# First expert's down product ahead of the last four chunks of the second gather, in a two-layer transformer block with a mixture of experts

### Which function is being tuned?

```python
experts, gates = route(h_flat, router_w, router_b)      # 2 of 32 for each token
xs = h_pad[slot_tok].reshape(n_blocks, MOE_BLOCK, d)    # tokens gathered by expert
def expert_block(args):
    xb, e = args
    return (jax.nn.silu(xb @ w_gate[e]) * (xb @ w_up[e])) @ w_down[e]
ys = ys * slot_gate[:, None]
return jax.ops.segment_sum(ys, slot_tok, num_segments=n + 1)[:n]
```

### What was edited?

Before, the order on TensorE was: chunks 0 to 3 of the second gather, transposes of expert 0, chunks 4 to 7, down product of expert 0. Now it is: chunks 0 and 1, transposes, chunks 2 and 3, down product, chunks 4 to 7. The PSUM banks of the second gather are given out anew, so that bank 6, which the down product writes, holds chunk 0 alone. ScalarE copies the transposes before it spreads chunk 3.

```diff
         def gather_bank(half, k):
 
-            b = ((5, 6, 7, 3), (6, 7, 3, 2))[half][k % 4]
+            b = ((5, 6, 7, 3, 5, 6, 7, 3), (6, 7, 3, 2, 7, 3, 2, 7))[half][k]
             return PS[:, b, 0:HALF]
@@ TensorE
                 pe.wait_ge(picked_in, 4 * L.l + 4)
-                for k in range(4):
-                    if k == 3:
-                        pe.wait_ge(slots_known, L.l + 1)
+                for k in range(2):
                     second_places(L, k)
                 pe.wait_ge(L.h_ready, 1)
                 transposes(None).then_inc(L.tr_done, 1)
-                for k in range(4, KC):
-                    pe.wait_ge((xs_v, xs_a)[k % 2], (9, 8)[k % 2] * L.l + k // 2 + 3)
+                pe.wait_ge(slots_known, L.l + 1)
+                for k in range(2, 4):
                     second_places(L, k)
                 pe.wait_ge(L.t_ready, 1)
-                pe.wait_ge(xs_v, 9 * L.l + 7)
+                pe.wait_ge(xs_v, 9 * L.l + 5)
                 pe.wait_ge(L.dn_in[L.slot(0)], 16)
                 down(L.slot(0)).then_inc(L.dn_done, 1)
+                pe.wait_ge(xs_a, 8 * L.l + 5)
+                second_places(L, 4)
+                pe.wait_ge(xs_v, 9 * L.l + 6)
+                second_places(L, 5)
+                pe.wait_ge(xs_a, 8 * L.l + 6)
+                second_places(L, 6)
+                pe.wait_ge(xs_v, 9 * L.l + 7)
+                second_places(L, 7)
                 gate_up_first(L, 1, 1, 0)
                 gate_up_second(L, 1, 1, 0)
@@ ScalarE
                 spread(L, 1, 1)
-                spread(L, 1, 3)
                 act.wait_ge(L.tr_done, 1)
                 nc.scalar.copy(t_sb[:, 256:512], PS[:, 5, 256:512]).then_inc(L.t_ready, 1)
-                for k in range(5, KC, 2):
+                for k in range(3, KC, 2):
                     spread(L, 1, k)
```

### What does the profiler show before the change?

The page is one execution under the profiler, slowest core; times in us unless marked ns, Lnnn a source line. Parts: engine busy times, 40 slices in busy tenths (PEclk is TensorE's granted clock), DMA queues, the critical chain, the costliest instruction groups (busy, mean ns, idle before and its releaser), DMA issues.

```text
span 1289.1 us, 13587 instructions
## 1 busy us (share of the span) xinstructions
PE 1187.5 (92%) x4996; PEld 489.9 (38%) x4998; DVE 452.1 (35%) x918; ACT 177.9 (14%) x375; POOL 71.9 (6%) x87
## 2 busy tenths in 40 slices
PE   6999998999999999999888999899999999988888
PEld 3444445644333333333233376443333333322332
DVE  4296776667211122111111146561112211122212
ACT  2211216622000000000000011410000000000000
POOL 0113100000000000000000000000000000000000
PEclk8999999999999999999999999999999999999999
DMA  9948759387999999999999997699999999999996
GB/s 352 397 184 348 277 188 402 133 328 303 422 421 421 422 422 422 421 422 422 422 421 421 416 401 314 266 356 423 420 422 422 421 422 422 421 422 422 421 421 281
DMA packets 81978, 485.59 MB, mean 377 GB/s; under 512 B 6162, under 2 KB 7698, under 8 KB 32788
## 3 DMA queue, kind: packets, MB, share of 16 engines
q1 hardware_dynamic: 80208, 481.91, 91.6%
q10 hardware_dynamic: 1732, 3.16, 0.7%
HBM read 484.00 MB, written 1.05 MB: 376 GB/s over the span
## 4 chain that ended last, share of the span: by engine, by line
PE 55%; SPq 29%; DMA 6%; DVE 5%; ACT 2%; issue 2%; DVEq 0%; POOL 0%; ACTq 0%
SPq L332 22%; PE PS L842 17%; PE PS L861 9%; PE PS L652 9%; PE PS L869 5%; SPq L340 4%; DMA ring<-in_moe_w_down 2%; PE PS L622 2%; PE PS L724 2%; PE PS L1061 2%; DMA ring<-in_moe_w_up 2%; SPq L422 1%; DMA TMP<-in_inv_n 1%; PE PS L1035 1%; DVE TMP L1826 1%
## 5 line engine op out<-in xcount | busy, mean ns | idle before, releaser
L842 PE MATMUL PS<-ring,KQH 128*64 128x512 f32 x2048 | 456.3, 594 | 22.2 <-DMA ring<-in_moe_w_up 21.1
L861 PE MATMUL PS<-ring,KQH 128*64 128x512 f32 x1024 | 233.8, 598 | 41.7 <-DVE TMP L1826 25.2
L842 PEld LDWEIGHTS PS<-ring,KQH 128*64 128x64 f32 x2048 | 148.2, 137 | 316.5 <-issue 264.4
L1844 DVE TENSOR_TENSOR KQH<-KQH,PS 128x256 f32<-128x256 f32 x64 | 39.0, 609 | 407.8 <-ACT KQH L1269 405.6
L861 PEld LDWEIGHTS PS<-ring,KQH 128*64 128x64 f32 x1024 | 70.8, 136 | 164.5 <-issue 129.4
L869 PE MATMUL PS<-TMP,KQH 128*128 128x512 f32 x256 | 126.4, 618 | 1.6 <-DVE TMP L1826 1.6
L1269 ACT ACTIVATE KQH<-PS 128x256 f32<-128x256 f32 x62 | 23.8, 384 | 684.1 <-PE PS L842 684.1
L652 PE MATMUL PS<-ring,KQH 128*128 128x512 f32 x256 | 114.0, 593 | 0.0
L1826 DVE TENSOR_TENSOR TMP<-PS,TMP 64x512 f32<-64x512 f32 x64 | 44.1, 689 | 132.3 <-PE PS L861 111.6
L1826 DVE TENSOR_TENSOR TMP<-PS,KQH 64x512 f32<-64x512 f32 x64 | 44.1, 689 | 132.0 <-PE PS L861 111.5
L485 POOL COPY KQH<-KQH 128x512 f32 x62 | 38.1, 616 | 814.3 <-PE PS L842 761.2
(11 more groups left out here) (248 smaller groups left out, 758.7 us busy)
## 6 DMA issues: line engine op xcount, KB each, us to landing
ring<-in_moe_w_gate SPq DMA_DIRECT2D x128, 1024.0 KB, 25.3
ring<-in_moe_w_up SPq DMA_DIRECT2D x128, 1024.0 KB, 26.4
ring<-in_moe_w_down SPq DMA_DIRECT2D x64, 2048.0 KB, 27.0
ring<-in_ada_w SPq DMA_DIRECT2D x23, 2048.0 KB, 13.6
ring<-in_attn_w_in SPq DMA_DIRECT2D x2, 4096.0 KB, 12.7
ring<-in_attn_w_in SPq DMA_DIRECT2D x2, 2048.0 KB, 21.0
ring<-in_attn_w_out SPq DMA_DIRECT2D x1, 4096.0 KB, 24.1
ring<-in_pool_w_in SPq DMA_DIRECT2D x2, 2048.0 KB, 31.8
```

What stands on the lines that cost most here:

```text
L842: ins = mm(PS[64 * f:64 * f + 64, 4, :], xs[:, k, 0:SLOTS], gu_w[s][:, :, k, 256 * f:256 * f + 256], start=k == 0, stop=k == KC - 1)
L861: ins = mm(PS[64 * f:64 * f + 64, b, :], lhs, dn_w[s][:, c, 512 * f:512 * f + 512], start=c == 0, stop=c == 3)
```

### How fast was the old version?

| what | value |
|---|---|
| measured time | 1291.49 us |
| the profiled execution | 1290.91 us, its span 1289.1 us |
| granted TensorE clock, mean | 0.996 |
| TensorE busy | 1187.5 us (92%) |
| VectorE busy | 452.1 us (35%) |
| DMA | 485.59 MB, mean 377 GB/s |
| DMA issues of one expert | gate 2 x 1024 KB, up 2 x 1024 KB, down 2048 KB |
| DMA rate, 400 to 700 us | 422 GB/s, share 1.01 |
| last four chunks of the second gather, layer 0 | 16 matmuls, the first at 306.47 us, the last at 308.35 us |
| first gather matmul after gate and up of expert 0, layer 0 | 304.31 us |
| VectorE ends h of expert 0, layer 0 | 304.92 us, for 0.62 us |

### What happened to the run time?

New time over old: 1.0068, so slower.

The changed kernel takes 1300.8 us (median of four runs, 1299.32 to 1302.59) against 1291.8 us before: a ratio of 1.0068, 95% interval 1.0054 to 1.0083, or 9.0 us slower. I had forecast 1297.0 us in a range up to 1299.5: the direction was right, the size too small, and the measured time lies above the range. The profiled execution took 1300.35 us.

What follows compares the result with a forecast made beforehand. The prediction took DMA to bound the kernel through the expert phases and summed 1291.5 us + 2.8 (layer 0) + 2.6 (layer 1) to about 1297; it forecast 1297.0 us, range 1293.5 to 1299.5.

Steps and rivals of the forecast that it cites:

- The loads bound the expert phases, so only gaps count: Expert phases: DMA moves 422 GB/s without pause, 14.9 us per expert; only opening or closing a gap in loads counts.
- The down product goes 1.65 us earlier and its load too: Layer 0: expert 0's down product ends about 1.65 us earlier; expert 3's down load ends near 317.3, not 319.0 us.
- The last chunk 3.8 us later, expert 1's gate and up 2.0, the chain 3.9, the next down load 3.9: Layer 0: these delays follow the moved gather chunks; the next down load is issued at 330.0 us, not 326.11.
- 2.8 us lost in layer 0: Layer 0: expert 4's down load begins near 331.7 in place of 328.9 us; DMA loses 2.8 us for good.
- 2.6 us in layer 1: Layer 1: the same stretch as in layer 0 recurs, counted as a loss of 2.6 us.
- The window copies: Layer 0: they trail the last gather chunk; TensorE waits about 1.6 us, and a load begins 0.6 us later.
- The way to the other side, slack in the chain and the copies: Both layers: no new gap, earlier down load kept, 2 x 1.65 us, 1288.2 us; chance 0.05 for faster by over 0.2%.

### Why the forecast had the direction right and the size too small

The main cause of the 9.0 us is VectorE's serial chain of positions, choice and overflow tiles. With the down product in front of the last four chunks of the gather, VectorE stands 4.2 us until it can move chunk 4 out of PSUM, and everything it does for expert 1 starts 4.0 us later. This costs twice: the weight loads, which bound the kernel, get a gap, and TensorE waits for VectorE, behind which, in layer 1, its clock fell to half. With the positions alone moved into VectorE's 4.2 us wait, the changed kernel took 1294.8 us in place of 1300.8. In the kernel before, holding the chain alone until the down product had ended gave 1301.4 us against 1291.4.

**The loads bound the expert phases, so only gaps count: right.** By the bytes moved, the changed kernel's loads are behind those of the kernel before by the same 3.9 us at 350 and at 700 us.

**The down product goes 1.65 us earlier and its load too: right, and worth nothing.** The load went out 1.66 us earlier, but the one behind it went out 2.2 us later than before, so the gap only moved behind the down load. The forecast let a load begin 1.75 us after its issue; that is a start at full rate, worked out from the bytes of one 4 us window, and in half-microsecond windows of the same trace the first bytes move between 313.0 and 313.5 us (262 GB/s), about 1 us after the issue at 312.25. The forecast for layer 0 came out even so.

**The last chunk 3.8 us later, expert 1's gate and up 2.0, the chain 3.9, the next down load 3.9: right.** The trace has 4.0, 2.2, 4.0 and 4.0 us, once the 1.1 us are taken off by which this execution came later to the stretch.

**2.8 us lost in layer 0: right in this execution.** The loads lost 2.7 us.

**2.6 us in layer 1: this is the step that failed; it lost 5.1.** TensorE's clock stood nowhere in the sum, which is to say at nothing. The forecast moved the down product of expert 1 by 3.9 us and kept its 3.65 us. It had itself put two longer waits on TensorE (for the window copies and for the chain) and took from them only the later start. The waits were 1.59, 1.44, 0.85 and 0.86 us with 7.1 us of product between the first two; before the change TensorE had no wait over 0.9 us there. The clock, 1.00 up to 868 us, was 0.50 in 868 to 872, and the down product took 6.40 us; its end is what the next down load waits for. With the waits filled, the clock stayed at 1.00, the product took 3.65 us, and layer 1 lost 2.5 us, close to the 2.6 forecast.

The Trainium skill describes this on the page "TensorE: Matmul & The Clock Gate", section "HAM oscillation — how this bites in real kernels": waits between stretches of matmuls, in its example on DMA, make the next stretch start throttled. The trace agrees in kind: 1.2 in place of 2.4 GHz behind the waits in layer 1, and none of it where they were filled. But the waits of the page's example are some 3 to 5 us each, and here, where the clock fell, none was over 1.6 us.

**The size of the missing term.** With TensorE's waits filled with unread products, and nothing else altered, the changed kernel took 1296.4 us, 4.4 us less than without them and 5.0 us more than the kernel before. The sum of the forecast was 5.4: it priced the order of the work and left out the clock. Of the 4.4 us the profiles show 2.4 in the two stretches, and it comes from layer 1 (5.1 against 2.5 us); 0.9 us more arose in these two executions before 290 us, where the kernels are the same, and the rest was not seen. In the profiled execution of the changed kernel the loads were 1.1 us behind by 100 us already, far ahead of the change; executions of all kernels differ by that much there, so it isn't put down to the change.

**The window copies: a side cause, as forecast, but perhaps dearer than I had it.** I gave them 0.6 us a layer, hidden behind the chain. Held in the kernel before, with the clock kept up, they cost 2.8 us in all (1.7 to 4.4 by its interval); there they kept TensorE waiting 2.46 us before its wait was filled, against 1.59 in the change. The chain held in the same way cost 3.9. In the change the two run side by side, which would explain why together they came to 5.0 and not to 6.7; but the 5.0 is 3.6 to 7.2 by its interval, so that is not shown. What the changed kernel still loses with its positions moved, 3.4 us, fits the copies, which still keep TensorE waiting 1.59 us; that remainder was not taken apart.

**The way to the other side, slack in the chain and the copies: it did not come about.** Each, held alone, made the kernel slower, also with the clock kept up (3.9 and 2.8 us).

### What carries over to other kernels?

Before moving a product ahead of work that feeds other engines, follow each engine's own order of instructions: an engine that must handle the late pieces first takes all that stands behind them along, even what doesn't need them, and the remedy may be to reorder that engine too. When a forecast adds a wait to TensorE, ask what the clock does behind it, above all where another wait stands close by: price the next product at both levels. A run in which waits are filled with unread products helps to tell the clock's share from the wait's own, and an experiment that adds a wait should be paired with one.

### What did the runs show of the hardware?

The clock fell without any long wait. In these stretches of the changed kernel no wait of TensorE was over 1.6 us. In layer 1 TensorE was busy for 1.70 us in the 4 us before the fall (864 to 868 us). In layer 0 of the same execution the 4 us from 322.4 to 326.4 us had it busy for only 1.43 us, and the clock stayed at 1.00: nearly the same waits, with the emptier stretch in the layer where nothing fell (the window, its length, busy time and count of PE, PEld, DVE, ACT and POOL, then clock, DMA share and GB/s):

```profile
322.40:326.40 4.00, 1.43 (x9) 0.71 (x8) 2.48 (x4) 0.38 (x1) 0.61 (x1) 1.00 1.02 428
864.00:868.00 4.00, 1.70 (x10) 0.74 (x8) 2.69 (x6) 0.38 (x1) 0.61 (x1) 1.00 1.01 426
```

So neither the longest wait nor the busy time of the stretch foretells the fall by itself in these traces, and what does was not found. Behind one wait of 2.46 us a window stood at 0.62, and with one of 3.24 us came windows at 0.70 and 0.50. With one wait of 1.59 us, and none behind it over 0.9 us (positions moved), the clock stayed at 1.00 in both layers.

The price was up to 2.8 us for a product of 3.65 us (6.40, 6.45 and 5.85 us), and it did not fade: the loads were as far behind at 1270 us as at 890 us (9.4 us), because they, and not TensorE, bound the rest.
